# The middle tap of the feed-forward's short convolution, taken from PSUM by ScalarE in place of VectorE

## The chip, the core and the metric

The kernel runs on one core of a Trainium2 chip. The core has a matrix engine (TensorE, in the profile PE, with its weight loads as PEld), three engines for elementwise work (VectorE = DVE, ScalarE = ACT, GpSimd = POOL) and a queue for transfers (SP). The metric is the device time of one execution in microseconds.

## The reference

Two layers of a generator over 1024 latent tokens and 256 context tokens, 1024 channels wide. Layer 0 mixes tokens with a gated depthwise convolution of width 31, layer 1 with windowed attention. Each layer ends with a gated feed-forward of 2816 channels, which has a centred depthwise convolution of width 3 between the up-projection and the gate. The convolution is this function, with k = 3:

```python
def depthwise_conv(x, w, b):
    """Centred depthwise conv over positions. x (B, L, C), w (K, C), b (C,)."""
    k = w.shape[0]
    half = (k - 1) // 2
    y = lax.conv_general_dilated(
        x, w[:, None, :].astype(x.dtype), window_strides=(1,), padding=[(half, half)],
        dimension_numbers=("NWC", "WIO", "NWC"), feature_group_count=x.shape[-1])
    return y + b
```

So a channel of the gate or of the value half, at position t, is tap 0 times u[t-1], plus tap 1 times u[t], plus tap 2 times u[t+1], plus a bias. The feed-forward multiplies SiLU of the gate half with the value half and projects the product down.

## The kernel before

Activations lie with 128 channels on the partitions and tokens along the row. In layer 0 the 1280 tokens go through the feed-forward in two chunks of 640, in layer 1 the 1024 latent tokens in two chunks of 512; the first chunk of a layer is computed four columns wider (644, 516), for the convolution's right neighbour. `n_out` is 640 or 512.

Matrix products are done in three passes, high times high, low activations times high weights, high activations times low weights. A tile of weights (a unit, 128 columns of the weight matrix) is loaded as `raw`; ScalarE copies its high part (`w_hi`, `split`, L422), VectorE subtracts to get the low part (`w_lo`, `split`, L767), and TensorE multiplies (`unit`, L1175). There are two slots j = 0 and 1 for the weights, and two for the results in PSUM. `up` handles a pair of units, the gate channels in slot 0 and the value channels in slot 1; 22 pairs a chunk, in three groups of 8, 7 and 7 (`GROUPS`), 88 pairs in all. After each group four `down` pairs multiply the group's products (`z_hi`, `z_lo`).

In a pair, ScalarE copies a finished unit from PSUM into `ug` or `uv` (L616, L623) and counts `evacuated`; TensorE reuses a PSUM slot when the unit two before has been evacuated. VectorE's `conv3` then takes the middle tap with the bias (L985), waits for it, and adds the tap of the left neighbour (L989 for the first column, L991) and of the right neighbour (L1000; L995 keeps the edge column for the next chunk). ScalarE does SiLU in place on `cg` (L625), VectorE multiplies (L1019), ScalarE makes `z_hi` from the product one half pair later (`zh`, L605), and VectorE makes `z_lo` (`zl`, L978). The first `down` unit of a group starts when all `z_lo` of the group but the last are there, and its last tile waits for the last one.

The order on each engine is written out by hand. On VectorE a pair is: w_lo of this pair's slot 1, convolution of the gate half, z_lo of the pair before, w_lo of the next pair's slot 0, convolution of the value half, product. On ScalarE: w_hi of slot 1, copy of the gate half, z_hi of the pair before, w_hi of the next slot 0, copy of the value half, SiLU. Most pairs run in hardware loops; the first pair of a group stands ahead of its loop.

Some work of other chunks is put between these steps (hosted). In the first group of each layer's second chunk, whose eight pairs are unrolled, the norm of the first chunk's result is done (`head`): ScalarE squares the tile in pair 0 (L436) and takes the root in pair 3 (L440), VectorE sums (pair 1), takes the reciprocal (pair 4, L777), scales (pair 5) and updates `h` (pairs 6 and 7). In the third group of three chunks VectorE starts the next chunk's norm in the first pair (`tail`, L804). VectorE's hosted step stands behind the product and ahead of the next w_lo.

Of the kernel before, what the change touches and what calls it, by code (L numbers as in the profile page):

```python
# [23 lines left out]
ALU = mybir.AluOpType  # L24
# [7 lines left out]
P = 128  # L32
# [135 lines left out]
def backbone(nc, xT, wstream, adastream, vec, consts, bconsts, rope, out):  # L168
    ph, n_pairs = plan()
    with ExitStack() as ctx:  # L170
# [8 lines left out]
        def sb(name, shape, dt, offset):  # L179
            return nc.alloc_sbuf_tensor_at(name, shape, dt, offset=offset)  # L180
# [14 lines left out]
        z_lo = sb("z_lo", [P, 8, 640], F32R, rZ + 8 * 640 * 4)  # L195
        ug = sb("ug", [P, 648], F32, rF)
        uv = sb("uv", [P, 648], F32, rF + 2592)
        cg = sb("cg", [P, 640], F32, rF + 2 * 2592)
        cv = sb("cv", [P, 640], F32, rF + 2 * 2592 + 2560)
        dw_acc = sb("dw_acc", [P, CC - 640 + PAD], F32, rF + 2 * 2592)  # L200
        ada_row = sb("ada_row", [2, 2, 2 * P], F32, rF + 2 * 2592 + 2688)
        assert (CC - 640 + PAD) * 4 <= 2688 and 2 * 2592 + 2688 + 2048 <= 4 * 2592
# [73 lines left out]
        def above_zero(value):  # L276

            return not isinstance(value, int) or value > 0
# [133 lines left out]
        def _(act):  # L412
# [92 lines left out]
            for x in ph:  # L505
# [91 lines left out]
                if kind == "ffn":  # L597
                    w, n_out = x["w"], ch["n"]
                    q, p, d = x["q"], x["p"], x["d"]
                    head, tail = x.get("head"), x.get("tail")  # L600
                    for gi, (f0, nf) in enumerate(GROUPS):
                        def zh(p, i):

                            act.wait_ge(prod_done, p + 1)
                            A(z_hi[:, ds(i, 1), 0:n_out], cv[:, 0:n_out].unsqueeze(1), ACT.Copy).then_inc(zh_done, 1)  # L605

                        def up(i, q=q, p=p, d=d):
                            q, p = q + i, p + i
                            split(q, 1)
                            if above_zero(3 * p):  # L610
                                act.wait_ge(gate_conv, 3 * p)
                            if first_of(i):
                                if above_zero(d):
                                    act.wait_ge(y_added, d)
                            act.wait_ge(unit_done, 2 * q + 1)
                            A(parted(ug[:, 0:w], w), slot(0, w), ACT.Copy).then_inc(evacuated, 1)  # L616
                            if not first_of(i):
                                zh(p - 1, i - 1)
                            split(q + 1, 0)
                            if above_zero(3 * p):  # L620
                                act.wait_ge(val_conv, 3 * p)
                            act.wait_ge(unit_done, 2 * q + 2)
                            A(parted(uv[:, 0:w], w), slot(1, w), ACT.Copy).then_inc(evacuated, 1)  # L623
                            act.wait_ge(gate_conv, 3 * p + 3)
                            A(cg[:, 0:n_out], cg[:, 0:n_out], ACT.Silu).then_inc(silu_done, 1)  # L625
                            if head and gi == 0 and i == 0:
                                post_squares(head)
                            if head and gi == 0 and i == 3:
                                root(head["s"] + 5, head["chunk"]["n"])
                        repeat_or_unroll(act, nf, up, head and gi == 0)  # L630
                        q, p = q + nf, p + nf
                        zh(p - 1, nf - 1)

                        def down(i, q=q, p=p, d=d, gi=gi):
                            q = q + i
                            for j in range(2):
                                split(q + j, 1 - j)
                                if tail and gi == 2 and j == 1:
                                    pre_tiles(tail, i)
                                if head and gi == 0 and first_of(i) and j == 0:  # L640
                                    act.wait_ge(norm_step, head["s"] + 9)
                                    if "store" in head:
                                        store(head)
                                act.wait_ge(unit_done, 2 * q + j + 1)
                                if gi == 0:
                                    dst = wide["y4"][:, ds(2 * i + j, 1), 0:n_out].rearrange("p o (a b) -> p (o a) b", a=n_parts(n_out))
                                else:
                                    if above_zero(d + 2 * i + j - 1):
                                        act.wait_ge(y_added, d + 2 * i + j - 1)
                                    if first_of(i) and j == 0:  # L650
                                        act.wait_ge(zl_done, p)
                                    dst = parted((ug, uv)[j][:, 0:n_out], n_out)
                                A(dst, slot(j, n_out), ACT.Copy).then_inc(evacuated, 1)
                            if tail and gi == 1 and i == 0:
                                pre_squares(tail)
                            if tail and gi == 1 and i == 2:
                                root(tail["s"] + 5, tail["w"])
                        if q + 4 == n_pairs:
                            repeat(act, 3, down)
                            down(3)  # L660
                        else:
                            repeat_or_unroll(act, 4, down, tail and gi > 0)
                        q += 4
                        if gi:
                            d += KT
# [93 lines left out]
        def _(dve):  # L759
# [96 lines left out]
            for x in ph:  # L856
# [111 lines left out]
                if kind == "ffn":  # L968
# [5 lines left out]
                    for gi, (f0, nf) in enumerate(GROUPS):  # L974
# [6 lines left out]
                        def conv3(u, dst, signal, p, f):  # L981

                            tap = [col(f"cw{l}", f * 4 + t) for t in range(4)]
                            edge = u_edge[:, ds(f, 1)]
                            TS(dst[:, 0:n_out], u[:, 0:n_out], tap[1], tap[3], ALU.mult, ALU.add).then_inc(signal, 1)  # L985
                            dve.wait_ge(signal, 3 * p + 1)
                            cuts = [(1, n_out)] if cut_at is None else [(1, cut_at), (cut_at + 1, n_out)]
                            if not leftmost:
                                STT(dst[:, 0:1], edge, tap[0], dst[:, 0:1], ALU.mult, ALU.add)  # L989
                            for lo, hi in cuts:  # L990
                                last = STT(dst[:, lo:hi], u[:, lo - 1:hi - 1], tap[0], dst[:, lo:hi], ALU.mult, ALU.add)  # L991
                            last.then_inc(signal, 1)
                            dve.wait_ge(signal, 3 * p + 2)
                            if leftmost:
                                nc.vector.tensor_copy(edge, u[:, n_out - 1:n_out])  # L995
                                cuts = [(0, n_out)]
# [6 lines left out]
                        def up(i, q=q, p=p, f0=f0):  # L1003
                            q, p = q + i, p + i
                            split(q, 1)
                            if above_zero(p):
                                dve.wait_ge(prod_done, p)
                            dve.wait_ge(evacuated, 2 * q + 1)
                            conv3(ug, cg, gate_conv, p, f0 + i)
                            if not first_of(i):  # L1010
                                zl(p - 1, i - 1)
                            split(q + 1, 0)
                            if above_zero(p):
                                dve.wait_ge(zl_done, p)
                            dve.wait_ge(evacuated, 2 * q + 2)
                            conv3(uv, cv, val_conv, p, f0 + i + FT)
                            dve.wait_ge(silu_done, p + 1)
                            dve.wait_ge(val_conv, 3 * p + 3)
                            TT(cv[:, 0:n_out], cg[:, 0:n_out], cv[:, 0:n_out], ALU.mult).then_inc(prod_done, 1)  # L1019
                            if head and gi == 0:  # L1020
                                if i == 1:
# [432 lines left out]
```

## Time and profile before

| | |
|---|---|
| median of 3 runs | 3512.6 us (3512.51 to 3517.2) |
| profiled execution | 3511.75 us, its span 3510.1 us |
| granted TensorE clock, mean | 0.916 |
| busy: TensorE / weight loads / VectorE / ScalarE | 84% / 73% / 60% / 35% |
| chain that ended last, by engine | TensorE 64%, VectorE 18%, nothing that shows 9%, ScalarE 7% |
| the matmuls' share of it (L1175) | 53% |
| copies from PSUM (L616 and L623) | 176, 0.654 us mean |
| middle taps (L985) | 176, 0.58 us mean |

The profiled execution's time is the span from its first to its last instruction and 1.65 us around it. Busy shares are means over stages with different limits. The feed-forwards run from 844 to 1868 us (layer 0) and from 2677 to 3480 us (layer 1).

### The profile page before, as it was taken

To read this page: it belongs to the slowest core of one execution; us is meant where nothing else is said; L and a number is where in the kernel's file an instruction comes from. 1 tells how busy PE (TensorE), PEld (TensorE's weight loads), DVE (VectorE), ACT (ScalarE), POOL (GpSimd) and SP (SyncE) were. 2 spreads that over 40 slices of the span, in tenths; PEclk is the share of its full clock that TensorE was granted. 3 is DMA by queue.
4 is the path that set the end of the run, shared out by engine and by line. 5 is a ranking of instruction groups with operands and counts; after the bars stand their busy time and mean duration, and the time that the engine had idled before them with its cause. 6 is when DMAs were issued, how large, how long until landed. Compare 5 with 4: busy or idle time off the path is not lost.

```text
span 3510.1 us, 46695 instructions
## 1 busy us (share of the span) xinstructions
PE 2945.1 (84%) x17168; PEld 2552.0 (73%) x17168; DVE 2108.8 (60%) x2904; ACT 1211.8 (35%) x1744; POOL 139.7 (4%) x176
## 2 busy tenths in 40 slices
PE   6994883664999898899997578989875998989996
PEld 3773662664999898899896456767665997967785
DVE  3996998456635555735555446656446565664655
ACT  3113111343323233323232335656433333432332
POOL 0100000000000000000000002222100000000000
PEclk9996986886999999999998789999997999999998
DMA  6441330110222222122122110000021222323232
GB/s 239 172 148 36 132 108 23 42 48 24 72 72 72 66 78 63 60 77 78 60 84 70 50 51 23 1 1 1 25 72 38 95 90 78 96 77 109 90 96 78
DMA packets 69254, 254.02 MB, mean 72 GB/s; under 512 B 6672, under 2 KB 6928, under 8 KB 67984
## 3 DMA queue, kind: packets, MB, share of 16 engines
q1 hardware_dynamic: 54976, 202.60, 17.8%
q0 software_dynamic: 10880, 41.95, 3.6%
q10 hardware_dynamic: 3280, 7.86, 0.6%
q8 instruction: 78, 1.28, 0.2%
q14 instruction: 40, 0.33, 0.0%
HBM read 248.19 MB, written 4.19 MB: 72 GB/s over the span
## 4 chain that ended last, share of the span: by engine, by line
PE 64%; DVE 18%; issue 9%; ACT 7%; DVEq 1%; DMA 1%; POOL 0%; SPq 0%; ACTq 0%
PE PS L1175 53%; PE PS L1356 4%; DVE c L933 2%; PE PS L1343 2%; DVE w_lo L767 2%; DVE dw_acc L936 2%; DVE t L773 2%; DVE h L852 1%; DVE rms L777 1%; PE PS L1329 1%; PE PS L1184 1%; ACT t L436 1%; ACT a_hi L463 1%; PE PS L1330 1%; ACT w_hi L422 1%
## 5 line engine op out<-in xcount | busy, mean ns | idle before, releaser
L1175 PE MATMUL PS<-a_hi,w_hi 128*128 128x320 f32 (+3 forms) x3456 | 898.8, 328 | 249.5 <-DVE a_lo L811 157.5
L1175 PE MATMUL PS<-a_lo,w_hi 128*128 128x320 f32 (+3 forms) x3456 | 884.3, 324 | 0.0
L1175 PE MATMUL PS<-a_hi,w_lo 128*128 128x320 f32 (+3 forms) x3456 | 880.9, 323 | 0.0
L1175 PEld LDWEIGHTS PS<-a_hi,w_hi 128*128 128x128 f32 x3456 | 602.2, 195 | 294.0 <-DVE a_lo L811 163.3
L767 DVE TENSOR_TENSOR w_lo<-raw,w_hi 128x1024 fp32r<-128x1024 f32 x364 | 442.5, 1220 | 369.3 <-ACT w_hi L422 362.9
L1175 PEld LDWEIGHTS PS<-a_lo,w_hi 128*128 128x128 f32 x3456 | 603.3, 195 | 26.1 <-issue 2.1
L1175 PEld LDWEIGHTS PS<-a_hi,w_lo 128*128 128x128 f32 x3456 | 601.0, 194 | 25.7
L422 ACT ACTIVATE w_hi<-raw 128x1024 fp32r<-128x1024 f32 x364 | 382.1, 1050 | 2.0 <-DVE y L1045 1.4
L1175 PE MATMUL PS<-z_hi,w_hi 128*128 128x320 f32 (+1 forms) x1056 | 305.7, 344 | 23.9 <-DVE z_lo L978 17.0
L1175 PE MATMUL PS<-z_lo,w_hi 128*128 128x320 f32 (+1 forms) x1056 | 301.5, 340 | 0.0
L1175 PE MATMUL PS<-z_hi,w_lo 128*128 128x320 f32 (+1 forms) x1056 | 300.7, 339 | 0.0
L1175 PEld LDWEIGHTS PS<-z_hi,w_hi 128*128 128x128 f32 x1056 | 186.5, 191 | 47.4 <-DVE z_lo L978 21.1
L933 DVE SCALAR_TENSOR_TENSOR c<-z,vec_sb,c (+2 forms) x240 | 213.1, 888 | 0.0
L623 ACT ACTIVATE uv<-PS 128x644 f32<-128x644 f32 (+3 forms) x88 | 57.6, 654 | 434.0 <-PE PS L1175 434.0
L936 DVE SCALAR_TENSOR_TENSOR dw_acc<-z,vec_sb,dw_acc 128x625 f32<-128x625 f32 (+1 forms) x224 | 199.0, 889 | 0.0
L1175 PEld LDWEIGHTS PS<-z_hi,w_lo 128*128 128x128 f32 x1056 | 186.8, 191 | 14.6
L1175 PEld LDWEIGHTS PS<-z_lo,w_hi 128*128 128x128 f32 x1056 | 186.8, 191 | 13.6
L616 ACT ACTIVATE ug<-PS 128x644 f32<-128x644 f32 (+3 forms) x88 | 57.5, 654 | 378.9 <-PE PS L1175 378.9
L985 DVE TENSOR_SCALAR cv<-uv,vec_sb 128x640 f32<-128x640 f32 (+1 forms) x88 | 51.1, 580 | 213.5 <-ACT uv L623 213.5
L407 POOL TENSOR_SCALAR prob<-prob,soft 128x640 f32<-128x640 f32 (+1 forms) x128 | 102.8, 818 | 1878.4 <-DVE soft L1154 1878.4
L1184 PE MATMUL PS<-t,cst 128*128 128x320 f32 (+3 forms) x64 | 30.9, 625 | 154.1 <-DVE t L773 115.3
L985 DVE TENSOR_SCALAR cg<-ug,vec_sb 128x640 f32<-128x640 f32 (+1 forms) x88 | 51.0, 579 | 172.1 <-ACT ug L616 172.1
(160 smaller groups left out, 3474.2 us busy)
## 6 DMA issues: line engine op xcount, KB each, us to landing
raw<-wstream SPq DMA_DIRECT2D x364, 512.0 KB, 3.5
z<-adastream POOLq DMA_DIRECT2D x24, 1024.0 KB, 6.1
c<-adastream POOLq DMA_DIRECT2D x16, 1024.0 KB, 7.9
ada_first<-adastream SPq DMA_DIRECT2D x4, 2048.0 KB, 20.2
h<-xT SPq DMA_DIRECT2D x1, 2560.0 KB, 15.0
h<-xT ACTq DMA_DIRECT2D x1, 2560.0 KB, 11.4
out<-h ACTq DMA_DIRECT2D x1, 2048.0 KB, 9.5
out<-h ACTq DMA_DIRECT2D x2, 1024.0 KB, 4.3
```

Source lines behind the costliest of these rows:

```text
L407: nc.gpsimd.tensor_scalar(pr, pr, soft[:, 4, g % 2, hh:hh + 1], 1.0, ALU.mult, ALU.mult).then_inc(prob_scaled, 1)
L422: A(w_hi[:, j], raw[:, j], ACT.Copy).then_inc(hi_ready, 1)
L623: A(parted(uv[:, 0:w], w), slot(1, w), ACT.Copy).then_inc(evacuated, 1)
L767: TT(w_lo[:, j], raw[:, j], w_hi[:, j].bitcast(F32), ALU.subtract).then_inc(lo_ready, 1)
L773: TT(t[:, 0:n], t[:, 0:n], t[:, n:2 * n], ALU.add).then_inc(norm_step, 1)
L933: STT(even, src, tap, even, ALU.mult, ALU.add).then_inc(dw_even, 1)
L936: STT(odd, src, tap, odd, ALU.mult, ALU.add).then_inc(dw_odd, 1)
L985: TS(dst[:, 0:n_out], u[:, 0:n_out], tap[1], tap[3], ALU.mult, ALU.add).then_inc(signal, 1)
L1175: last = MM(PS[:, 2 * j + m, 0:n], wt[:, j, k, :], mv[:, k, m * n:(m + 1) * n], start=(k == 0 and p_ == 0), stop=(k == tiles - 1 and p_ == 2))
L1184: last = MM(PS[:, bank + m, 0:n], ones, t0_ap[:, m * n:(m + 1) * n], start=True, stop=True)
L1343: last = nc.tensor.transpose(PS[:, 4 + t // 4, t % 4 * BLK:(t % 4 + 1) * BLK], prob[m // QPK % 2][:, m % QPK, t * BLK:(t + 1) * BLK], ident)
L1356: last = MM(PS[0:64, 6 + H % 2, 0:2 * BLK], v_sb[:, tile, kv * HD:(kv + 1) * HD], pT[:, t, H % 2 * 2 * BLK:(H % 2 + 1) * 2 * BLK], start=( ...
```

## The change

VectorE's middle tap and its wait are gone. ScalarE still copies each finished unit into `ug` or `uv`, and then reads the same PSUM slot a second time and writes the middle tap with its bias into `cg` or `cv` (`first_tap`, an Identity with the tap as scale and the bias as bias, each a column of a table). `evacuated` is counted after this second read. The waits that guarded `cg` and `cv` on VectorE move to ScalarE: the gate tap waits for the last product, the value tap for the last `z_lo`. `gate_conv` and `val_conv` count two steps a pair in place of three. `cg` and `cv` grow to 648 columns, because ScalarE writes all `w` columns of the unit.

```diff
@@ -195,8 +195,8 @@
         z_lo = sb("z_lo", [P, 8, 640], F32R, rZ + 8 * 640 * 4)
         ug = sb("ug", [P, 648], F32, rF)
         uv = sb("uv", [P, 648], F32, rF + 2592)
-        cg = sb("cg", [P, 640], F32, rF + 2 * 2592)
-        cv = sb("cv", [P, 640], F32, rF + 2 * 2592 + 2560)
+        cg = sb("cg", [P, 648], F32, rF + 2 * 2592)
+        cv = sb("cv", [P, 648], F32, rF + 3 * 2592)
         dw_acc = sb("dw_acc", [P, CC - 640 + PAD], F32, rF + 2 * 2592)
         ada_row = sb("ada_row", [2, 2, 2 * P], F32, rF + 2 * 2592 + 2688)
         assert (CC - 640 + PAD) * 4 <= 2688 and 2 * 2592 + 2688 + 2048 <= 4 * 2592
@@ -604,24 +604,35 @@
                             act.wait_ge(prod_done, p + 1)
                             A(z_hi[:, ds(i, 1), 0:n_out], cv[:, 0:n_out].unsqueeze(1), ACT.Copy).then_inc(zh_done, 1)
 
-                        def up(i, q=q, p=p, d=d):
+                        def first_tap(dst, j, f, l=x["layer"]):
+
+                            return A(parted(dst[:, 0:w], w), slot(j, w), ACT.Identity, scale=col(f"cw{l}", f * 4 + 1),
+                                     bias=col(f"cw{l}", f * 4 + 3))
+
+                        def up(i, q=q, p=p, d=d, f0=f0):
                             q, p = q + i, p + i
                             split(q, 1)
-                            if above_zero(3 * p):
-                                act.wait_ge(gate_conv, 3 * p)
+                            if above_zero(2 * p):
+                                act.wait_ge(gate_conv, 2 * p)
                             if first_of(i):
                                 if above_zero(d):
                                     act.wait_ge(y_added, d)
                             act.wait_ge(unit_done, 2 * q + 1)
-                            A(parted(ug[:, 0:w], w), slot(0, w), ACT.Copy).then_inc(evacuated, 1)
+                            A(parted(ug[:, 0:w], w), slot(0, w), ACT.Copy)
+                            if above_zero(p):
+                                act.wait_ge(prod_done, p)
+                            first_tap(cg, 0, f0 + i).then_inc(evacuated, 1)
                             if not first_of(i):
                                 zh(p - 1, i - 1)
                             split(q + 1, 0)
-                            if above_zero(3 * p):
-                                act.wait_ge(val_conv, 3 * p)
+                            if above_zero(2 * p):
+                                act.wait_ge(val_conv, 2 * p)
                             act.wait_ge(unit_done, 2 * q + 2)
-                            A(parted(uv[:, 0:w], w), slot(1, w), ACT.Copy).then_inc(evacuated, 1)
-                            act.wait_ge(gate_conv, 3 * p + 3)
+                            A(parted(uv[:, 0:w], w), slot(1, w), ACT.Copy)
+                            if above_zero(p):
+                                act.wait_ge(zl_done, p)
+                            first_tap(cv, 1, f0 + i + FT).then_inc(evacuated, 1)
+                            act.wait_ge(gate_conv, 2 * p + 2)
                             A(cg[:, 0:n_out], cg[:, 0:n_out], ACT.Silu).then_inc(silu_done, 1)
                             if head and gi == 0 and i == 0:
                                 post_squares(head)
@@ -982,15 +993,13 @@
 
                             tap = [col(f"cw{l}", f * 4 + t) for t in range(4)]
                             edge = u_edge[:, ds(f, 1)]
-                            TS(dst[:, 0:n_out], u[:, 0:n_out], tap[1], tap[3], ALU.mult, ALU.add).then_inc(signal, 1)
-                            dve.wait_ge(signal, 3 * p + 1)
                             cuts = [(1, n_out)] if cut_at is None else [(1, cut_at), (cut_at + 1, n_out)]
                             if not leftmost:
                                 STT(dst[:, 0:1], edge, tap[0], dst[:, 0:1], ALU.mult, ALU.add)
                             for lo, hi in cuts:
                                 last = STT(dst[:, lo:hi], u[:, lo - 1:hi - 1], tap[0], dst[:, lo:hi], ALU.mult, ALU.add)
                             last.then_inc(signal, 1)
-                            dve.wait_ge(signal, 3 * p + 2)
+                            dve.wait_ge(signal, 2 * p + 1)
                             if leftmost:
                                 nc.vector.tensor_copy(edge, u[:, n_out - 1:n_out])
                                 cuts = [(0, n_out)]
@@ -1003,19 +1012,15 @@
                         def up(i, q=q, p=p, f0=f0):
                             q, p = q + i, p + i
                             split(q, 1)
-                            if above_zero(p):
-                                dve.wait_ge(prod_done, p)
                             dve.wait_ge(evacuated, 2 * q + 1)
                             conv3(ug, cg, gate_conv, p, f0 + i)
                             if not first_of(i):
                                 zl(p - 1, i - 1)
                             split(q + 1, 0)
-                            if above_zero(p):
-                                dve.wait_ge(zl_done, p)
                             dve.wait_ge(evacuated, 2 * q + 2)
                             conv3(uv, cv, val_conv, p, f0 + i + FT)
                             dve.wait_ge(silu_done, p + 1)
-                            dve.wait_ge(val_conv, 3 * p + 3)
+                            dve.wait_ge(val_conv, 2 * p + 2)
                             TT(cv[:, 0:n_out], cg[:, 0:n_out], cv[:, 0:n_out], ALU.mult).then_inc(prod_done, 1)
                             if head and gi == 0:
                                 if i == 1:
```

## Rows read from the trace of the kernel before

**Rows 1.** TensorE's waits, 843 to 3500 us (engine, waited for: total us, times, longest)
```profile
PE PS L1175 <- DVE z_lo L978: 17.0, 12, 2.5
```
**Rows 2.** TensorE's waits in two hosted stretches and at one tail
```profile
PE PS L1175 <- DVE w_lo L767: 14.1, 5, 4.2
...
PE PS L1175 <- DVE w_lo L767: 13.7, 5, 3.8
...
PE PS L1175 <- DVE w_lo L767: 4.0, 1, 4.0
```
**Rows 3.** Timelines, loops of layer 1's second and first chunk (start us, us, instruction)
```profile
3273.71 0.60 ACT L623 ACTIVATE uv<-PS 128x512 f32<-128x512 f32 x1 [3.61 <-PE PS L1175]
...
3274.65 0.55 DVE L985 TENSOR_SCALAR cv<-uv,vec_sb 128x512 f32<-128x512 f32 x1 [1.50 <-ACT uv L623]
3275.36 0.22 DVE L989 SCALAR_TENSOR_TENSOR cv<-u_edge,vec_sb,cv 128x1 f32<-128x1 f32 x1 [0.16 <-DVE cv L985]
...
3277.78 1.22 DVE L767 TENSOR_TENSOR w_lo<-raw,w_hi 128x1024 fp32r<-128x1024 f32 x1
...
3279.08 0.47 PE L1175 MATMUL PS<-a_hi,w_hi 128*128 128x512 f32 x1
...
2705.86 1.22 DVE L767 TENSOR_TENSOR w_lo<-raw,w_hi 128x1024 fp32r<-128x1024 f32 x1
...
2707.38 0.28 PE L1175 MATMUL PS<-a_hi,w_hi 128*128 128x258 f32 x1
```
**Rows 4.** Timelines, unrolled stretch of layer 0's second chunk, pair 4
```profile
1425.24 0.71 ACT L623 ACTIVATE uv<-PS 128x640 f32<-128x640 f32 x1 [4.75 <-PE PS L1175]
...
1426.05 0.61 DVE L985 TENSOR_SCALAR cv<-uv,vec_sb 128x640 f32<-128x640 f32 x1 [2.32 <-ACT uv L623]
1426.70 0.22 DVE L989 SCALAR_TENSOR_TENSOR cv<-u_edge,vec_sb,cv 128x1 f32<-128x1 f32 x1
...
1435.02 0.63 PE L1175 MATMUL PS<-a_hi,w_hi 128*128 128x320 f32 x1 [2.85 <-DVE w_lo L767]
```
**Rows 5.** Groups by line and shape, whole span (busy us, mean ns | idle before)
```profile
L985 DVE TENSOR_SCALAR cv<-uv,vec_sb 128x640 f32<-128x640 f32 x44 | 27.0, 614 | 127.8 <-ACT uv L623 127.8
L985 DVE TENSOR_SCALAR cv<-uv,vec_sb 128x512 f32<-128x512 f32 x44 | 24.1, 547 | 85.7 <-ACT uv L623 85.7
...
L623 ACT ACTIVATE uv<-PS 128x640 f32<-128x640 f32 x22 | 15.5, 706 | 131.4 <-PE PS L1175 131.4
...
L556 ACT ACTIVATE ug<-PS,vec_sb 128x640 f32<-128x640 f32 x16 | 12.7, 796 | 173.9 <-PE PS L1175 173.9
...
L478 ACT ACTIVATE t<-t,mod 128x512 f32<-128x512 f32 x16 | 12.1, 804 | 0.0
```
**Rows 6.** Timelines around ScalarE's squares and roots, second chunks of both layers
```profile
1360.95 0.71 ACT L623 ACTIVATE uv<-PS 128x640 f32<-128x640 f32 x1 [5.35 <-PE PS L1175]
1361.55 0.73 ACT L625 ACTIVATE cg<-cg 128x640 f32<-128x640 f32 x1
...
1366.55 1.04 ACT L422 ACTIVATE w_hi<-raw 128x1024 fp32r<-128x1024 f32 x1
...
1368.91 0.56 PE L1175 MATMUL PS<-a_hi,w_hi 128*128 128x320 f32 x2 [1.03 <-DVE w_lo L767]
...
1414.53 1.05 ACT L422 ACTIVATE w_hi<-raw 128x1024 fp32r<-128x1024 f32 x1
...
1417.95 0.31 PE L1175 MATMUL PS<-a_hi,w_hi 128*128 128x320 f32 x1
...
3139.87 1.05 ACT L422 ACTIVATE w_hi<-raw 128x1024 fp32r<-128x1024 f32 x1
...
3140.95 1.23 DVE L767 TENSOR_TENSOR w_lo<-raw,w_hi 128x1024 fp32r<-128x1024 f32 x1 [0.35 <-ACT w_hi L422]
```
**Rows 7.** Stages: two hosted units (us, busy by engine, granted clock, DMA share, GB/s)
```profile
1435.02:1443.78 8.76, 8.76 (x50) 8.76 (x51) 4.49 (x8) 0.00 (x0) 0.00 (x0) 0.82 0.38 120
1472.92:1480.22 7.30, 7.30 (x50) 7.30 (x51) 4.49 (x8) 0.34 (x1) 0.00 (x0) 1.00 0.37 123
```

## The prediction, made before the changed kernel was run

> **What bounds the kernel now.** I read the waits of TensorE first, because TensorE carries most of the chain. In the feed-forward layers it waits for three things. The a_lo tiles at the start of a chunk are outside the change. The other two hang on the convolution: z_lo, the end of a group's last convolution (12 waits, 17.0 us) [rows 1], and the low weight halves w_lo, which VectorE makes in the same queue as the taps. The w_lo waits come in hosted stretches, where VectorE does another chunk's norm between a convolution and the next w_lo: five waits, 14.1 us, in the second chunk of layer 0, five, 13.7 us, in the second chunk of layer 1 [rows 2]. Each of the three chunks with a tail has one more; the first took 4.0 us [rows 2]. So of 176 passes through the convolution (88 pairs, gate and val) some 25 show TensorE as waiting.
>
> The rest is steady, but not loose everywhere. In the loops of layer 1's second chunk the val-side w_lo ends at 3277.78 + 1.22 = 3279.00 and TensorE's next unit starts at 3279.08 [rows 3]: this chain sets the pace there and has no room. In the first chunk of that layer w_lo ends at 2707.08 and its unit starts at 2707.38 [rows 3]. As 0.08 is about the handover, the room there is some 0.22 us. Layer 0's units are longer and leave more.
>
> **What an exposed pass costs now.** The steps are copy, middle tap, side taps, product. In an unrolled stretch, 640 columns, the copy starts at 1425.24, the middle tap at 1426.05, the first side tap at 1426.70: 1.46 us from copy to side taps [rows 4]. In a loop with 512 columns it is 3273.71, 3274.65 and 3275.36: 1.65 us [rows 3]. The loop is slower because 0.34 us pass between the copy's end (3274.31) and the tap, against 0.10 in the unrolled stretch; I put the 0.24 down to address arithmetic of the loop counter after the wait.
>
> **The change, part by part.**
> Removed: 176 VectorE taps of 0.614 us (640 columns) or 0.547 (512) [rows 5], some 102 us of VectorE time. Most of it stands in idle time and is worth nothing; what counts is when the side taps can start.
>
> Added: 176 ScalarE instructions that read PSUM with a scale and a bias pointer. No row has that form. From below: a copy of the same tile, 0.706 (640) [rows 5] and 0.60 (512) [rows 3]. With one pointer the 640 form took 0.796, so a pointer is 0.09. From above: the modulation line, two pointers, from SBUF, 0.804 at 512 [rows 5]. I take 0.706 + 0.18 = 0.886 and 0.60 + 0.18 = 0.78, nearest to the modulation row, which has both pointers. The tap also follows closely on the copy: the instruction after a copy started 0.60 after the copy's start although the copy took 0.71 [rows 6]; I take 0.60 and, with the same overlap of 0.1, 0.50 for 512. The tap's own successor is then 0.79 or 0.68 later.
>
> New length of an unrolled pass: 0.60 + 0.886 + 0.10 = 1.59 against 1.46, so +0.13. At 512 it is 0.50 + 0.78 + 0.10 = 1.38 against some 1.29 (the loop's 1.65, less 0.24 for the delay and 0.12 for the loop's longer step between the two taps), so +0.09. In a loop: 0.50 + 0.78 + 0.34 = 1.62 against 1.65, so about zero. The bounds there are -0.27, if only 0.10 of delay is left because the arithmetic went with the removed tap, and +0.1, if all of the step between the taps' arithmetic moves behind the wait.
>
> The rows 5 say that the multiply and add is dearer on ScalarE, 0.886 (estimated) against 0.614. The Trainium skill ("ScalarE: Activation LUTs", section "Rules for kernel authors") says that multiplies and adds belong on VectorE and not on ScalarE. By that rule the whole difference would be a loss, which is the second rival below.
>
> Moved waits. ScalarE now waits for the last product before the gate tap, and for the last z_lo before the val tap. Behind these waits stand z_hi, the next w_hi and SiLU, and for these VectorE and then TensorE. Both waits are over in time. In the loop pass of rows 3 the product ends about where w_lo starts, at 3277.78, and the next gate copy comes only when the unit that ends near 3279.08 is done. The z_lo of the pair before takes the product's place behind the gate convolution, so it too ends some 4.1 us after the gate copy, in a unit of over 5 us. I cost both at nothing; without that cover each would hold up the whole ScalarE queue. The `evacuated` signal comes one tap later, but a PSUM slot is reused only after a whole unit of the other slot, so TensorE does not feel it. No DMA is moved; the weight loads wait for w_lo and follow it.
>
> Where ScalarE itself is the path, the tap costs its whole step. In the first hosted pair SiLU, the squares and w_hi follow the val copy in one queue; w_hi ends at 1366.55 + 1.04 = 1367.59 and TensorE starts at 1368.91 after a gap of 1.03 [rows 6]. That is +0.79. Its counterpart in layer 1 is +0.68. In layer 1 the w_hi behind the square root, at 3139.87, holds VectorE for 0.35 us [rows 6], and I take w_lo there to be just in time: +0.68 again. In layer 0 that w_hi ends at 1415.58, w_lo could end at 1416.8, and its unit starts at 1417.95 [rows 6]: over 1 us of room, so nothing.
>
> **The sum.** ScalarE's own path: 0.79 + 0.68 + 0.68 = 2.15. Hosted passes: layer 0, four w_lo gaps and the z_lo after them, 5 × 0.13 = 0.65; layer 1, 5 × 0.09 = 0.45, and 0.1 more where a table load in front of SiLU makes the product late. Three tail passes, one of them also with a late product: 0.13 + 0.13 + 0.19 = 0.45. The z_lo waits after loops: 10 × 0 = 0, between -2.7 and +1. Loops of the last chunk: 12 × 0, between -1.0 (12 × 0.08, all that TensorE could win) and +1.2. Together +3.8 us. The profiled execution took 3511.75 us, so 3515.6; the median of the runs is 0.85 above it, so 3516.4. I say 3516.5, a change of 0.11%. About 0.2%, 7 us, is what a measurement of this kernel can tell from no change.
>
> **Rivals.**
> *The tap starts late in the loops (slower).* Between two ScalarE instructions there now stand a wait on a counter and two computed addresses. VectorE shows 0.34 us for such work after a wait [rows 3]. If ScalarE paid as much behind the copy's end, the tap would start 0.94 after the copy's start in place of 0.50, so +0.44. In the last chunk's loops nothing absorbs it: 12 × 0.44 = 5.3; in layer 1's first chunk 19 × (0.44 - 0.22) = 4.2; at the z_lo waits 10 × 0.44 = 4.4. With the 3.8 above that is 17.7 us: 3530 us. From a delay of 0.15 us on it decides (12 × 0.15 + 10 × 0.15 = 3.3, with 3.8, make 7). For it: the last chunk has no room. Against it: ScalarE's sequencer can work while the copy runs, and VectorE's delay follows a wait that was open to the last moment. Chance 0.11.
>
> *The price is paid in full.* If the tap hid nothing behind the copy, each exposed pass would pay the difference of the two engines: 0.27 at 640 and 0.23 at 512. That makes 12 × 0.27 + 11 × 0.23 = 5.8 us over the 13 hosted and tail passes and the 10 z_lo waits, in place of 1.65: 3520.6 us. Against it stands the 0.60 step of rows 6. Chance 0.05.
>
> *The address work goes away with the removed tap.* Loop passes become up to 0.27 shorter: -2.7 at z_lo and -1.0 in the last chunk's loops. 3512 to 3513.5 us, no change to be measured. Chance 0.18.
>
> *The clock (faster).* After a hosted gap a unit took 8.76 us at a granted clock of 0.82, a mean of the levels 1.2 and 2.4 GHz; after a shorter gap 7.30 at 1.00 [rows 7]. So one such spell costs 1.46. Five or six fewer would be worth 7 us or more. But the gaps (2.85 us before the slow unit [rows 4]) change by a twentieth, and grow; I expect a spell more or less. Chance 0.04, to 3505.
>
> **How the numbers follow.** Forecast 0.62; address work gone 0.18; late tap 0.11; full price 0.05; clock 0.04. The first two are no measurable change: 0.80. Slower: 0.11 + 0.05 = 0.16. Faster: 0.04. The forecast's own range is 3513.5 to 3519.5. The 8-in-10 range takes in the lower end of the loop terms (3515.6 - 2.7 - 1.0 = 3511.9) and a spell less, 3510.5, and above it the full price and a spell more, 3522.
>
> **What the profile after would show.** Right: 176 ScalarE taps of 0.78 and 0.89 us, each 0.50 or 0.60 after its copy's start; VectorE some 100 us less busy; the first hosted pairs' gaps before w_lo longer by 0.7 to 0.8, the other hosted gaps by about 0.1; the units of the last chunk's loops as far apart as before. Wrong: a tap in the loops that starts 0.15 us or more later than that step, TensorE gaps that ScalarE ends, more table loads, or loop units in layer 1 further apart by over 0.1 us.

## The result, and the profile after

The change made the kernel slower: median 3523.99 us (20 runs, 3516.19 to 3527.39) against 3512.73 (20 runs of the kernel before on the same chip, 3510.72 to 3517.98). The ratio is 1.0026 with an interval of 1.0019 to 1.0033. Of 3512.7 us that is 9.1 us (6.7 to 11.6), just past the bound of 0.2%. The runs of the kernel before fall into two groups, 13 from 3510.7 to 3513.0 us and 7 from 3516.5 to 3518.0, with its profiled execution in the lower one, so the medians lie 11.3 us apart, the profiles 12.0, and the ratio, which agrees with that of the means, is the figure to go by. I had forecast +3.8 us and no measurable change. 3521.9 us by the ratio lies just inside my range (to 3522), the median of 3523.99 lies 2 us above it.

The profiled execution took 3523.79 us, its span is 3522.1, 12.0 longer than before. The page, busy times:

```profile
PE 2957.6 (84%) x17168; PEld 2561.9 (73%) x17168; DVE 2006.6 (57%) x2728; ACT 1339.4 (38%) x1920; POOL 140.0 (4%) x176
```

VectorE has 176 instructions and 102 us fewer, ScalarE 176 and 128 us more: the work was moved as planned. TensorE itself is busy 12.5 us longer with the same matmuls (2945.1 before). So its matmuls became slower, which points to its clock.

I then split the span at the chunk borders and at the ends of the two hosted stretches. The right half of the table is the time that TensorE spent at the lower of its two granted levels, added up from the clock's records in the trace.

| stage | before, us | after, us | at 1.2 GHz before | after |
|---|---|---|---|---|
| ahead of the first feed-forward | 843.7 | 845.5 | 272.5 | 279.6 |
| layer 0, first chunk | 500.4 | 500.0 | 22.5 | 22.1 |
| layer 0, second chunk, hosted stretch | 144.7 | 148.0 | 15.6 | 22.5 |
| layer 0, its loops | 370.5 | 370.4 | 14.9 | 14.6 |
| between the feed-forwards | 817.2 | 817.5 | 196.0 | 196.3 |
| layer 1, first chunk | 404.8 | 404.7 | 19.1 | 19.0 |
| layer 1, second chunk, hosted stretch | 118.2 | 124.9 | 12.4 | 26.1 |
| layer 1, its loops | 245.2 | 244.2 | 6.8 | 6.8 |
| end | 65.3 | 66.9 | 27.3 | 31.0 |

Of the 12.0 us, 10.0 lie in the two hosted stretches. The loops became shorter by 1.6. The 1.8 ahead of the first feed-forward and the 1.6 at the end lie where nothing was edited, and go with 7.1 and 3.7 us more at the lower clock.

The hosted stretches in the view of stages (us, busy by engine, granted clock, DMA share, GB/s), before and then after:

```profile
1344.12:1488.86 144.74, 128.12 (x815) 126.26 (x815) 95.47 (x142) 44.41 (x52) 0.00 (x0) 0.95 0.19 59
3081.38:3199.57 118.19, 102.14 (x410) 80.40 (x410) 80.10 (x110) 40.02 (x52) 0.00 (x0) 0.95 0.22 72
```
```profile
1345.53:1493.55 148.02, 130.38 (x814) 128.52 (x814) 85.76 (x126) 56.72 (x68) 0.00 (x0) 0.92 0.18 58
3086.17:3211.05 124.88, 107.29 (x410) 84.32 (x410) 71.33 (x94) 50.63 (x68) 0.00 (x0) 0.90 0.21 68
```

Both stretches ran at a mean clock of 0.95 before. A mean of the levels 0.5 and 1 gives the time at the lower one: (1 - 0.90) / 0.5 of 124.88 is 25 us, against (1 - 0.95) / 0.5 of 118.2, 12 us. By the table, summed before rounding, the two stretches spent 48.7 us at 1.2 GHz, against 28.0 before.

TensorE's waits for w_lo in the same stretches (the answers to [rows 2]), and its waits for z_lo in the feed-forwards ([rows 1]):

```profile
PE PS L1180 <- DVE w_lo L778: 15.1, 5, 4.3
...
PE PS L1180 <- DVE w_lo L778: 15.2, 6, 3.8
...
PE PS L1180 <- DVE z_lo L989: 15.4, 11, 2.6
```

So the idle time at w_lo grew by only 1.0 and 1.5 us, and the z_lo waits shrank by 1.6. The gaps, with the z_lo waits that end the stretches, explain 1.02 + 1.54 = 2.56 of the 10.0 us. The other 7.4 are longer busy time of TensorE: 2.3 in layer 0 and 5.1 in layer 1, with 6.9 and 13.7 us more at 1.2 GHz.

The tap itself, groups by line and shape (the two forms with `n_out` columns):

```profile
L609 ACT ACTIVATE cv<-PS,vec_sb 128x640 f32<-128x640 f32 x22 | 19.4, 882 | 0.0
L609 ACT ACTIVATE cv<-PS,vec_sb 128x512 f32<-128x512 f32 x22 | 17.0, 775 | 0.0
```

The unrolled pass of [rows 4], in timelines of ScalarE, VectorE and TensorE:

```profile
1429.12 0.71 ACT L631 ACTIVATE uv<-PS 128x640 f32<-128x640 f32 x1 [3.97 <-PE PS L1180]
1429.72 0.88 ACT L609 ACTIVATE cv<-PS,vec_sb 128x640 f32<-128x640 f32 x1
...
1430.63 0.22 DVE L998 SCALAR_TENSOR_TENSOR cv<-u_edge,vec_sb,cv 128x1 f32<-128x1 f32 x1 [2.96 <-ACT cv L609]
...
1438.95 0.41 PE L1180 MATMUL PS<-a_hi,w_hi 128*128 128x320 f32 x1 [2.90 <-DVE w_lo L778]
```

Copy to side taps is 1.51 us where I said 1.59: the tap starts 0.60 after the copy and takes 0.88, but the handover to VectorE is 0.03 and not 0.10. The gap behind grew by 0.05 (2.85 in [rows 4]).

The loop pass of [rows 3]:

```profile
3285.36 0.60 ACT L631 ACTIVATE uv<-PS 128x512 f32<-128x512 f32 x1 [3.06 <-PE PS L1180]
3285.85 0.78 ACT L609 ACTIVATE cv<-PS,vec_sb 128x512 f32<-128x512 f32 x1
...
3286.92 0.22 DVE L998 SCALAR_TENSOR_TENSOR cv<-u_edge,vec_sb,cv 128x1 f32<-128x1 f32 x1 [2.38 <-ACT cv L609]
...
3289.34 1.22 DVE L778 TENSOR_TENSOR w_lo<-raw,w_hi 128x1024 fp32r<-128x1024 f32 x1
...
3290.72 0.40 PE L1180 MATMUL PS<-a_hi,w_hi 128*128 128x512 f32 x1
```

The tap starts 0.49 after its copy: no address work shows on ScalarE. Copy to side taps is 1.56, before 1.65. VectorE still starts 0.29 after the tap's end, so most of the 0.34 stayed. w_lo ends at 3290.56, 0.16 ahead of its unit; before it was 0.08.

ScalarE's own path in the first hosted pair, layer 0 ([rows 6]), and the two gaps of layer 1 that answer to it. The first of these was, before the change:

```profile
3102.32 0.50 PE L1175 MATMUL PS<-a_hi,w_hi 128*128 128x512 f32 x1 [1.42 <-DVE w_lo L767]
```

After it:

```profile
1363.01 0.88 ACT L609 ACTIVATE cv<-PS,vec_sb 128x640 f32<-128x640 f32 x1
1363.79 0.74 ACT L636 ACTIVATE cg<-cg 128x640 f32<-128x640 f32 x1
1364.41 4.48 ACT L436 ACTIVATE t<-y 128x5120 f32<-128x5120 f32 x1
1368.79 1.04 ACT L422 ACTIVATE w_hi<-raw 128x1024 fp32r<-128x1024 f32 x1
...
1371.15 0.63 PE L1180 MATMUL PS<-a_hi,w_hi 128*128 128x320 f32 x2 [1.80 <-DVE w_lo L778]
...
3107.83 0.50 PE L1180 MATMUL PS<-a_hi,w_hi 128*128 128x512 f32 x1 [2.08 <-DVE w_lo L778]
...
3149.95 0.50 PE L1180 MATMUL PS<-a_hi,w_hi 128*128 128x512 f32 x1 [0.58 <-DVE w_lo L778]
```

SiLU starts 0.78 after the tap, and behind it squares, w_hi, w_lo and TensorE shift with it. The gaps grew by 0.77, 0.66 (from 1.42) and 0.58 (from none), against my 0.79, 0.68 and 0.68.

What followed these gaps shows in layer 1's hosted stretch, cut at its gaps: after, and then in experiment e9 (told below), whose gaps there are those of before but for one of 0.61 in the middle.

```profile
3086.17:3107.83 21.66, 19.57 (x72) 15.37 (x73) 7.45 (x11) 9.77 (x11) 0.00 (x0) 0.87 0.16 48
3107.83:3124.42 16.59, 12.92 (x48) 10.09 (x48) 10.88 (x15) 6.78 (x10) 0.00 (x0) 0.90 0.21 64
3124.42:3164.14 39.72, 36.30 (x148) 28.79 (x148) 23.66 (x32) 19.78 (x27) 0.00 (x0) 0.95 0.25 80
3164.14:3182.20 18.06, 14.18 (x49) 11.03 (x49) 11.12 (x13) 5.46 (x8) 0.00 (x0) 0.78 0.20 58
3182.20:3198.10 15.90, 13.77 (x49) 10.72 (x49) 9.41 (x16) 4.83 (x8) 0.00 (x0) 0.84 0.21 67
```
```profile
3080.31:3101.20 20.89, 19.47 (x73) 15.36 (x73) 8.57 (x13) 8.46 (x9) 0.00 (x0) 0.87 0.18 51
3101.20:3116.20 15.00, 11.34 (x48) 8.91 (x48) 11.92 (x16) 4.83 (x7) 0.00 (x0) 1.00 0.22 71
3116.20:3155.80 39.60, 36.31 (x149) 28.79 (x149) 27.00 (x38) 16.45 (x22) 0.00 (x0) 0.96 0.25 80
3155.80:3171.00 15.20, 11.40 (x48) 8.92 (x48) 12.15 (x14) 4.13 (x6) 0.00 (x0) 1.00 0.22 70
3171.00:3186.10 15.10, 13.00 (x48) 10.09 (x48) 10.48 (x17) 4.07 (x6) 0.00 (x0) 0.89 0.21 71
```

The same 48 or 49 matmuls behind the first gap took 12.92 us of TensorE at a clock of 0.90, against 11.34 at 1.00. In the fourth row it is 14.18 at 0.78 against 11.40 at 1.00, though the gap ahead of that row grew only from 2.68 to 2.87 and the one that ends it from 3.81 to 3.85. Rows two, four and five are longer by 1.59, 2.86 and 0.80: 5.3 of the 6.2 us by which this stretch is longer than that of e9 (118.7).

### The profile page after: what moved, and what is told of

Same layout as the page of the kernel before. It is cut to its first block, busy times and chain, and to the rows that moved or that the text cites. A ratio compares the mean times of both kernels' runs of the same rounds, so it can differ in the third digit from the quotient of the medians.

```text
span 3522.1 us, 46466 instructions
## 1 busy us (share of the span) xinstructions
PE 2957.6 (84%) x17168; PEld 2561.9 (73%) x17168; DVE 2006.6 (57%) x2728; ACT 1339.4 (38%) x1920; POOL 140.0 (4%) x176
## 4 chain that ended last, share of the span: by engine, by line
PE 64%; DVE 18%; issue 9%; ACT 8%; DVEq 1%; DMA 1%; POOL 0%; ACTq 0%; SPq 0%
PE PS L1180 53%; PE PS L1361 4%; DVE c L944 2%; DVE w_lo L778 2%; PE PS L1348 2%; DVE dw_acc L947 2%; DVE t L784 2%; DVE h L863 1%; DVE rms L788 1%; PE PS L1334 1%; PE PS L1189 1%; ACT t L436 1%; ACT a_hi L463 1%; PE PS L1335 1%; ACT w_hi L422 1%
## 5 line engine op out<-in xcount | busy, mean ns | idle before, releaser
L1000 DVE SCALAR_TENSOR_TENSOR cv<-uv,vec_sb,cv 128x383 f32<-128x383 f32 (+2 forms) x110 | 74.5, 694 | 135.5 <-ACT cv L609 135.5
L1000 DVE SCALAR_TENSOR_TENSOR cg<-ug,vec_sb,cg 128x383 f32<-128x383 f32 (+2 forms) x110 | 74.5, 693 | 126.4 <-ACT cg L609 126.4
## 6 DMA issues: line engine op xcount, KB each, us to landing
ada_first<-adastream SPq DMA_DIRECT2D x4, 2048.0 KB, 20.5
h<-xT SPq DMA_DIRECT2D x1, 2560.0 KB, 15.6
```

## The experiments

My theory after the result: the tap lengthens the gap behind ScalarE's squares in pair 0 of each hosted stretch, and TensorE then runs more of the stretch at 1.2 GHz. The rivals: the loops cost it after all; VectorE's changed passes, not ScalarE's queue, do it; pair 3 with the root is the seat; or everything behind is merely shifted in time, and the clock falls where it happens to fall. All ratios are against the kernel before on the same chip, five rounds; medians of before were 3513.1, 3513.1 and 3512.8. "Hosted" gives the lengths of the two stretches in the profile and their time at 1.2 GHz; before it is 144.7 and 118.2, with 15.6 and 12.4. These are of one profiled execution each, which need not be the typical one: e4's took 5.1 us more than its median, e8's 2.5 less.

| run | median, us | ratio | hosted, us | at 1.2 GHz, us |
|---|---|---|---|---|
| e1 ScalarE's tap in the loops only | 3509.11 | 0.9985 (0.9976 to 0.9994) | 144.8, 118.8 | 15.8, 12.4 |
| e2 in the hosted pairs only | 3521.95 | 1.0020 (1.0011 to 1.0029) | 149.2, 124.8 | 22.9, 26.0 |
| e3 changed, w_hi ahead in pairs 0 and 3 | 3509.69 | 0.9987 (0.9978 to 0.9996) | 146.0, 119.0 | 23.1, 19.3 |
| e11 changed, w_hi ahead in pair 0 | 3511.38 | 0.9991 (0.9982 to 1.0000) | 146.0, 118.3 | 23.1, 15.9 |
| e4 before, delay in pairs 0 and 3 | 3519.10 | 1.0018 (1.0008 to 1.0028) | 148.4, 124.7 | 25.5, 26.0 |
| e8 before, delay in pair 0 | 3516.04 | 1.0009 (1.0000 to 1.0019) | 146.0, 122.0 | 20.5, 19.2 |
| e9 before, delay in pair 3 | 3512.21 | 0.9996 (0.9987 to 1.0005) | 144.7, 118.7 | 15.6, 12.3 |
| e10 before, double delay in pair 0 | 3521.16 | 1.0020 (1.0011 to 1.0029) | 145.9, 124.8 | 17.1, 26.0 |
| e5 before, delay ahead of the first feed-forward | 3513.06 | 0.9997 (0.9988 to 1.0006) | 144.2, 118.1 | 14.9, 12.4 |
| e6 before, w_hi ahead in pairs 0 and 3 | 3511.34 | 0.9992 (0.9983 to 1.0001) | 144.8, 118.6 | 18.5, 19.2 |
| e7 as e1, w_hi ahead in pairs 0 and 3 | 3507.84 | 0.9984 (0.9975 to 0.9993) | 142.7, 119.1 | 13.7, 19.2 |

### Loops or hosted pairs: e1 and e2

```diff
+                            copied = A(parted(ug[:, 0:w], w), slot(0, w), ACT.Copy)
+                            if head and gi == 0:
+                                copied.then_inc(evacuated, 1)
+                            else:
+                                if above_zero(p):
+                                    act.wait_ge(prod_done, p)
+                                first_tap(cg, 0, f0 + i).then_inc(evacuated, 1)
...
+                            if head and gi == 0:
+                                mids[0] += 1
+                                TS(dst[:, 0:n_out], u[:, 0:n_out], tap[1], tap[3], ALU.mult, ALU.add).then_inc(mid_tap, 1)
+                                dve.wait_ge(mid_tap, mids[0])
```

This is the gate half of e1 on ScalarE, and VectorE's tap. In e1 the 16 unrolled hosted pairs keep VectorE's middle tap and its waits, everything else has the change. e2 is the opposite.

> The middle tap stays on ScalarE in the loops and in the first pair of each group; in the sixteen unrolled hosted pairs VectorE takes it again, as before the change. Theory G (the longer TensorE gaps behind ScalarE's squares and roots in the hosted stretches, and the slow clock that follows them, make the loss): the hosted stretches are again 145 and 118 us long, the loops keep the 1.5 us that they won, so 3511 us. Theory P (the gaps' length is not the matter; any shift of the work against the clock's changes moves the number of slow spells): anything between 3511 and 3520. Theory L (the taps in the loops cost something that is not seen in the gaps): the loss of 9 to 11 us stays.

> The counterpart of the loops-only run: ScalarE takes the middle tap in the sixteen unrolled hosted pairs alone, VectorE keeps it in all other pairs. If the whole loss lies in the hosted stretches and the loops won 1.5 to 4 us, this is slower than the change itself: 3523 to 3527 us. If the loops have a part in the loss, less than 3520 us.

e1 is faster than the kernel before by 0.15%, some 5 us (2 to 8); e2 is slower by 0.20%, 7 us (4 to 10), near the whole change. Both medians miss the times expected: e1's lies 2 us under, e2's between its two cases. The hosted stretches of e2 have about the lengths and clocks of after. In e1 they are about those of before, although its gap in pair 0 of layer 1 is 1.72 us, 0.30 longer:

```profile
1342.91:1487.75 144.84, 128.26 (x814) 126.40 (x814) 95.40 (x142) 44.43 (x52) 0.00 (x0) 0.95 0.18 59
3080.28:3199.07 118.79, 102.07 (x409) 80.46 (x409) 80.05 (x110) 39.91 (x52) 0.00 (x0) 0.95 0.22 71
...
3199.07:3440.40 241.33, 238.00 (x1030) 192.83 (x1030) 120.95 (x164) 101.59 (x144) 0.00 (x0) 1.00 0.32 105
```

So the loss lies in the hosted pairs and the loops gain. The third row is the loops of the last chunk: 241.3 us against 245.2 before, without the 6.8 us at the lower clock which before and after have there. In the changed kernel they take 244.2, so 1.0 of the 3.9 us is the shorter passes and 2.9 the clock. The tap in the loops is not shown to be what changed the clock: e8 and e6 (below), whose loops are those of before, have no time at the lower clock there either and take 242.4 and 242.5 us. In e8:

```profile
3204.16:3446.56 242.40, 238.66 (x1030) 191.86 (x1030) 136.28 (x192) 82.78 (x116) 0.00 (x0) 1.00 0.31 104
```

Nor does the loops' clock follow the hosted stretch ahead of them: it is 1.00 in e6 and e8, where layer 1's stretch has 19.2 us at 1.2 GHz, and 0.99 in the kernel before, where it has 12.4. The two halves, +7.0 and -5.3, sum to some +2, the whole change is +9.1; the intervals (4 to 5 us either side for the halves' sum, 2.5 for the whole) leave a part that the halves don't explain.

### ScalarE's delay alone: e4, e9, e8, e10

```diff
+                            if head and gi == 0 and i in (0, 3):
+                                A(slot(3, w), parted(vec_sb[:, 0:w], w), ACT.Identity, scale=col("b_out", 0), bias=col("b_out", 1))
                             act.wait_ge(gate_conv, 3 * p + 3)
```

The kernel before with one more ScalarE instruction of the tap's price (0.886 and 0.778 us), ahead of SiLU. It writes PSUM that nobody reads. e8 has it in pair 0 alone, e9 in pair 3 alone, e10 has two of 0.78 us in pair 0.

> The kernel before, VectorE's taps unchanged, with one extra ScalarE instruction of the tap's size (an Identity with two pointers that writes an unused PSUM bank) ahead of SiLU in hosted pairs 0 and 3 of both second chunks; its output is used by nothing. Theory G: the same three TensorE gaps grow by 0.7 to 0.8 us each, 2.1 us in all, and slow spells come on top: 3516 to 3521 us. If lengthened gaps bring no spells, 3515 us. Theory L: at most the 2.1 us.

> The same with the extra instruction in hosted pair 3 alone. In layer 0 it is hidden; in layer 1 a TensorE gap of some 0.6 us arises. Theory G1: 0.7 us and no spell, as so short a gap brings none: 3513.5 us. Theory G3: 0.7 us and the longer spells of pairs 4 to 6 of layer 1, 3516 to 3518 us.

> The kernel before with the extra ScalarE instruction of the filler run ahead of SiLU in hosted pair 0 alone (both second chunks; its output is used by nothing). Theory G1 (any lengthened gap brings its own spell of slow clock): the gaps at pair 0 grow by 0.79 and 0.68 us, with one spell of 1.5 us each: about 3516.5 us. Theory G3 (the small new gap at pair 3 of layer 1 is what matters): 1.5 us and no spell, 3514.5 us.

> The kernel before with two extra ScalarE instructions (1.4 us together in each of the two second chunks, output used by nothing) in hosted pair 0, where one of them (1.5 us over both chunks) gave 3516.0 us. Gap length decides (G1): the time goes on rising by the 1.3 us of direct delay and about as much again in slow clock, 3518 to 3520 us. If it is where the later gaps fall and not how long this one is, the slow clock may as well go back to that of the kernel before: 3515 to 3516 us.

e4, two delays per stretch with VectorE's taps where they were, is slower by 0.18%, and its profile has hosted stretches about as long as those of the changed kernel:

```profile
1347.34:1495.72 148.38, 130.96 (x815) 129.10 (x815) 95.52 (x142) 45.91 (x54) 0.00 (x0) 0.91 0.18 57
3087.20:3211.90 124.70, 107.34 (x410) 84.33 (x410) 80.08 (x110) 41.30 (x54) 0.00 (x0) 0.90 0.21 68
...
3108.77 0.50 PE L1177 MATMUL PS<-a_hi,w_hi 128*128 128x512 f32 x1 [2.12 <-DVE w_lo L769]
```

e9 has a gap of 0.61 in layer 1 at pair 3 (0.58 after), and no measurable cost. So pair 3 alone is not the seat, and pair 0 is. There e8's gaps of 1.84 and 2.12 (from 1.03 and 1.42, together +1.5 us) cost 3.2 us (0 to 6.7), and e10's of 2.44 and 2.82 (+2.8) cost 7.0 (3.9 to 10.2): more than the gaps, in the points of both, beyond the interval in e10, whose median is 1 us above the time expected. In e10's row behind the lengthened gap the clock is as after, 0.90:

```profile
3105.00:3121.70 16.70, 13.03 (x49) 10.10 (x49) 12.00 (x16) 4.79 (x7) 0.00 (x0) 0.90 0.20 64
```

e4 costs some 4.5 us more than e8 and e9 together (6.3 against 3.2 - 1.4); the intervals of 3 us and more on each leave that undecided. The profiles point the same way (26.0 us at 1.2 GHz in layer 1's stretch in e4, 19.2 in e8, 12.3 in e9), so pair 3 may add to the loss where pair 0's gap has grown.

### The delay taken away: e3, e11, e6, e7

```diff
-                            split(q, 1)
+                            if not (head and gi == 0 and i in (1, 4)):
+                                split(q, 1)
...
+                            if head and gi == 0 and i in (0, 3):
+                                split(q + 1, 1)
                             if head and gi == 0 and i == 0:
                                 post_squares(head)
```

The w_hi that stood behind the squares and the root now stands ahead of them. e3 does this to the changed kernel; e11 in pair 0 alone; e6 does it to the kernel before; e7 to e1.

> The changed kernel, with w_hi of the next pair moved ahead of the squares (hosted pair 0) and of the root (hosted pair 3) on ScalarE. Theory G: the three gaps that the tap lengthened (1.80, 2.08, 0.58 us after the change) vanish with the spells that follow them, so 4.5 us and some two to four spells of 1.5 us less than the changed kernel: 3510 to 3516 us. Theory P: only the 4.5 us go, 3519 us, give or take spells. Theory L: 3519 us.

> The changed kernel with w_hi ahead of the squares in hosted pair 0 only; behind the root in pair 3 the order stays. If pair 0's gaps and what follows them make the loss: within 2 us of the full reorder, 3510 to 3511.5 us. If the short gap at pair 3 of layer 1 does: 3515 us or more.

> The kernel before, with w_hi of the next pair ahead of the squares (pair 0) and of the root (pair 3). The gaps of 1.03 and 1.42 us at pair 0 vanish: 2.5 us less, 3510.5 us; if a spell goes with each of them, 3508 us.

> The changed kernel with both mends: VectorE's tap in the unrolled hosted pairs, and w_hi ahead of the squares and of the root. The loops' 1.5 us and the 2.5 us of the two gaps come together, against the loops alone (3509.1 us): 3506.5 us. If the hosted stretches keep their slow spells without those gaps, 3509 us.

In e11 the pair-0 gaps are gone and the 0.58 at pair 3 stays. The time falls from 1.0026 to 0.9991, 12 us (8 to 16) for 3.9 us of gap, 2.45 of which the kernel before has too. Its stretches:

```profile
1342.93:1488.90 145.97, 130.14 (x814) 128.54 (x815) 85.67 (x126) 56.71 (x68) 0.00 (x0) 0.92 0.18 58
3080.16:3198.49 118.33, 102.98 (x410) 81.11 (x410) 71.31 (x94) 50.60 (x68) 0.00 (x0) 0.93 0.23 71
```

The clock did not return to 0.95 everywhere: layer 0's stretch still has 23.1 us at 1.2 GHz and is 1.2 us longer than before, although the gap of 1.03 us is gone. Against the changed kernel that stretch is 2.05 us shorter, little more than its gap of 1.80, while layer 1's is 6.55 shorter. So a gap removed doesn't always give its slow time back. e6 bears that out: two gaps of together 2.45 us gone, slow time up by 9.7, the time 0.08% lower with an interval that reaches no change; inconclusive. But with these gaps removed the kernel before and the changed one are alike within 4 to 5 us (e6 0.9992, e3 0.9987), so no loss outside them is to be seen. e7 is faster than the kernel before by 0.16% and has the lowest median, but can't be told from e1 or e3; its median lies between the two times expected.

### Is it a mere shift: e5

```diff
+                    if x["layer"] == 0 and x["which"] == 1:
+                        act.wait_ge(norm_step, s + 5)
+                        for bank in (6, 7):
+                            A(PS[:, bank, 0:512], vec_sb[:, 0:512], ACT.Identity, scale=col("b_out", 0), bias=col("b_out", 1))
                     root(s + 5, w)
```

> The kernel before, with two extra ScalarE instructions (1.3 us together, output used by nothing) ahead of the root of the norm that precedes the first feed-forward, where TensorE waits for it: all later work is shifted by about 1.3 us and no gap inside the feed-forwards changes. Theory G: 1.3 us longer, 3514 us, and hosted stretches of 145 and 118 us. Theory P: the number of slow spells in the hosted stretches changes, so a time that differs from 3514 us by several us.

The two instructions ran ahead of the norm's root, before the first feed-forward, and no gap of the feed-forwards changed. No change in time, and hosted clocks as before:

```profile
1346.33:1490.48 144.15, 127.55 (x814) 125.69 (x815) 95.42 (x142) 44.42 (x52) 0.00 (x0) 0.95 0.18 59
3082.82:3200.96 118.14, 102.09 (x410) 80.40 (x410) 80.06 (x110) 40.02 (x52) 0.00 (x0) 0.95 0.22 72
```

These stretches start 2.2 and 1.4 us later than before, those of e1 and e9 some 1.0 to 1.2 us earlier, and all four kernels have 14.9 to 15.8 and 12.3 to 12.4 us at 1.2 GHz there. So shifts of this size alone don't move the clock of the hosted stretches; others were not tried.

## Why the prediction fell short

**The failed step: the clock.** I wrote that the gaps "change by a twentieth, and grow; I expect a spell more or less", and put no clock in the sum and one spell more into the range. The sentence was right of the gap that I had looked at (2.85 to 2.90) and wrong of the one that I had costed myself at +0.79 and +0.68: that one grew by three quarters and by a half. The hosted stretches spent 20.7 us more at 1.2 GHz, and longer busy time of TensorE is 7.4 of their 10.0 us. The slow unit of [rows 7] has (1 - 0.82) / 0.5 of 8.76, 3.15 us at that level, for a price of 1.46; 20.7 us are 6.6 such units, 9.6 us at most, less what lies in the gaps themselves. I had this price and asked whether five or six spells fewer could save 7 us, never whether as many more could cost it. That 3521.9 still lies inside my range is luck: its upper end stood for the full price, which was not paid, and for one spell. The Trainium skill ("TensorE: Matmul & The Clock Gate", section "HAM oscillation — how this bites in real kernels") has waits that return in every round bring the clock down each time, and puts the loss at half of the throttled time. Half of 20.7 is 10.3, an estimate by that page, against the trace's 7.4.

That the lengthened gap in pair 0 brings the loss about is shown by e11 (taken away, the loss is gone), e4 (made by other means, with VectorE's taps as before, most of the loss is back) and e10 (lengthened on its own by 1.4 us in each layer, it costs 7 us). For the slow time behind the gap it is shown in layer 1: 26.0 to 26.1 us at 1.2 GHz in the changed kernel, e2, e4 and e10, 15.9 in e11, and 12.3 to 12.4 before and in e1, e5 and e9. In layer 0, where 6.9 of the 20.7 us lie, it stays open: e11 and e3 have 23.1 us there without the gap, the changed kernel 22.5 with it. e6 and e7, which have no gap there either but VectorE's old taps, have 18.5 and 13.7, so VectorE's changed passes are not ruled out for that part. Why gaps of nearly unchanged length later in layer 1's stretch are then followed by longer slow spells is not shown.

**ScalarE's own path, +2.15.** Right in size: 0.77, 0.66 and 0.58 are 2.01. Also right that layer 0's pair 3 has room.

**The tap's price and start.** 0.882 and 0.775, at 0.60 and 0.49 after the copy: right. No table load more, no TensorE gap that ScalarE ends.

**Hosted VectorE passes, 5 × 0.13 + 5 × 0.09, and the tails.** Too high in the hosted pairs: the gaps grew by 0.04 to 0.05 in layer 0 (2.85 to 2.90) and 0.01 to 0.04 in layer 1, because the handover from ScalarE is 0.03 in this form. One grew by 0.19 (2.68 to 2.87), the pass with the table load in front of SiLU, as costed (0.09 + 0.1). The three tail gaps grew by 0.12, 0.04 and 0.24, together 0.40 of the 0.45 costed.

**The loops, 22 × 0.** The rival of the address work was nearer: a loop pass is 0.09 shorter, and the loops' stages in the profile are 1.6 us shorter; the z_lo waits, most of which lie in these stages, shrank by as much. Its mechanism is hardly borne out, since VectorE still starts 0.29 after the tap, 0.05 less of the 0.24 that would have gone. e1's gain of some 5 us is more than these 1.6; in its profile 2.9 us are clock in the last loops, which the tap is not shown to have brought.

**The other rivals.** The late tap fell: 0.49 where 0.94 would have been late. The full price fell too. As for the rule that multiplies and adds belong on VectorE (the Trainium skill, "ScalarE: Activation LUTs", "Rules for kernel authors"): the price bears it out, 0.882 against 0.614, the time does not, since the kernel with the tap on ScalarE in the loops alone is faster (e1).

## What to carry to other kernels

An instruction added to an in-order queue is priced by what stands behind it, pair by pair: here the same tap gained a little in the loops, and lost in the pair where a long piece of other work (4.5 us in layer 0) and the next weights stood behind it. Where TensorE's gaps follow one another, a gap that grows by half is priced with the slow stretch that may follow, not by its own length alone; taking two such gaps away (e11) gave back two to four times their length here. If such a change is wanted, keep it where it gains (e1), or move the weights' high part ahead of the long work (e3); both kernels measured faster than the one before, by 0.15% and 0.13%.

## What the runs showed of the hardware that was not expected

- Behind pair 0's gap in layer 1 the clock was 1.00 at 1.42 us of gap (before, e9) and 1.72 (e1), and 0.90 at 2.08 (after), 2.12 (e8) and 2.82 (e10). In the row behind the gap of 2.7 to 2.9 us later on it was 1.00 before and in e9, 0.90 in e8, and 0.78 after and in e10, with gaps there that differ by 0.2 us at most.
- In layer 0 it is less regular: with no gap there (e11) the stretch has 23.1 us at 1.2 GHz, with 2.44 us (e10) 17.1. Some 2 of these 6 us lie in the first 20 us of the stretch, where TensorE has not yet come to that gap: the clock there was 0.87 before, 0.86 in e11 and 0.91 in e8 and e10, whose code up to there is that of before. So a single profile can differ by this much without any edit.
- A ScalarE instruction that reads PSUM with two pointers took 0.882 and 0.775 us, one with a constant table as its source 0.886 and 0.778; VectorE started 0.03 us after it in unrolled code and 0.29 after it in a loop.
